# A new order for the 32 tiles of a first projection, and first attention scores inside its last tile

### What does this kernel compute?

```python
def _layer(x, norm_w, w_in, qk_gain_q, qk_gain_k, rpb, conv_w, a_log, dt_bias, dn_norm_w, w_out):
    h = _rmsnorm(x, norm_w)
    proj = jnp.einsum('bld,de->ble', h, w_in)
    aq, ak, av, az, dq, dk, dv, dz, b_f, a_f, b_b, a_b = _split_proj(proj)
    heads = lambda t, n: t.reshape(B, L, n, -1)
    aq = _rmsnorm(heads(aq, NA_HEADS), qk_gain_q)
    ak = _rmsnorm(heads(ak, NA_HEADS), qk_gain_k)
    attn = _neighbourhood_attention(aq, ak, heads(av, NA_HEADS), rpb) * jax.nn.silu(az)
    qkv = jax.nn.silu(_centred_depthwise_conv(jnp.concatenate([dq, dk, dv], axis=-1), conv_w))
    dq, dk, dv = jnp.split(qkv, 3, axis=-1)
    dq, dk, dv = _l2norm(to_bhld(dq)), _l2norm(to_bhld(dk)), to_bhld(dv)
    ...                       # gates, a gated delta rule in both directions, norm, silu(dz)
    y = jnp.einsum('ble,ed->bld', jnp.concatenate([attn, delta], axis=-1), w_out)
    return x + y
```

### What was edited?

IN_ORDER gets another order in each of its four columns. By kind: column 0 was az, av, dv, dq, aq, ak, dk, dz and ends in aq, ak, dz, dk now; columns 1 and 2 were dv, dq, aq, ak, av, dk, az, dz and are az, dv, dq, aq, ak, av, dk, dz; column 3 was dv, dq, aq, ak, dk, dz, av, az and is dk, dv, dq, dz, aq, ak, az, av. Tile n goes to bank pair (n + 1) mod 3 instead of n mod 3. GpSimd's squares of convolved tiles are written one step later, ahead of the weights of that step. The scores of the first attention step come between the two halves of tile 31, its maxima into the last step of VectorE in the projection, and its exponentials into ScalarE's. Their buffers are placed earlier (the probabilities of pair 0 in X), and the loading of the decays waits for the Silu of tile 30, the last one that has one.

```diff
-for _c, _rows in enumerate([(12, 8, 24, 16, 0, 4, 20, 28), (24, 16, 0, 4, 8, 20, 12, 28), (24, 16, 0, 4, 8, 20, 12, 28),
-                            (24, 16, 0, 4, 20, 28, 8, 12)]):
+for _c, _rows in enumerate([(12, 8, 24, 16, 0, 4, 28, 20), (12, 24, 16, 0, 4, 8, 20, 28), (12, 24, 16, 0, 4, 8, 20, 28),
+                            (20, 24, 16, 28, 0, 4, 12, 8)]):
...
+    place_in = lambda n: slot((n + 1) % 3)
...
     def pe_inproj(e, w):
...
             if normed(n - 2):
                 normed_sum(n - 2)
+            if n == N_INPROJ - 1:
+                NA.sring.until[:] = [[(p_y, N_INPROJ - 3)], [(p_y, N_INPROJ - 2)]]
+                pe_scores(e, w, NA, na_operands, na_pairs[0])
             if 0 < n < N_INPROJ:
-                pe_half(e, w, n, slot(n % 3)[:, halves[1]], 1, I_.H, I_.Lo, ready).then_inc(*w_used.up(n))
+                pe_half(e, w, n, place_in(n)[:, halves[1]], 1, I_.H, I_.Lo, ready).then_inc(*w_used.up(n))
...
     def dve_inproj(e, w):
...
             if n == 4:
                 gates_3()
+            if n == N_INPROJ - 1:
+                for j in range(2):
+                    dve_tops(e, w, NA, na_table, na_pairs[0], j)
             m = n - 2
             if normed(m):
...
     def act_inproj(e, w):
...
+            if n == N_INPROJ:
+                for j in range(2):
+                    act_exps(e, w, NA, na_pairs[0], j)
             m = n - 1
...
     def pool_inproj(e, w):
...
+        def squares_small(m):
+            w.wait_ge(p_sqh, m)
+            e.tensor_tensor(I_.sql[:], I_.t1[:], I_.sqh[:].bitcast(F), SUB).then_inc(*p_sql.up(m))
+
         for n in steps_in:
+            if normed(n - 2) and conved(n - 2):
+                squares_small(n - 2)
             if n >= 1 and n + 2 < N_INPROJ:
                 pool_weights(e, w, n + 2)
-            if normed(n - 1):
-                w.wait_ge(p_sqh, n - 1)
-                e.tensor_tensor(I_.sql[:], I_.t1[:], I_.sqh[:].bitcast(F), SUB).then_inc(*p_sql.up(n - 1))
+            if normed(n - 1) and not conved(n - 1):
+                squares_small(n - 1)
             if n == N_INPROJ - 5:
                 na_small(e, w, 0, "q")
                 na_small(e, w, 0, "k")
...
         def P(self, i, j):
+            if self.bias and i == 0:
+                return X[:, j, :]
             return self.T.P[j][i % len(self.T.P[j])]
...
     def pe_na(e, w):
-        NA.sring.until[:] = [[(p_y, N_INPROJ - 2)], [(p_y, N_INPROJ - 1)]]
-        NA.tring.until[:] = [[(p_y, N_INPROJ - 3)], [(p_y, N_INPROJ - 3)], aside.until[0]]
+        NA.tring.until[:] = [[(p_y, N_INPROJ - 1)], [(p_y, N_INPROJ - 1)], aside.until[0]]
...
     def sp_delta_early(e, w):
         w.wait_ge(p_y, N_INPROJ - 1)
-        w.wait_ge(p_silu, N_INPROJ - 1)
+        w.wait_ge(p_silu, N_INPROJ - 2)
```

More of the change, by code:

```diff
@@ L242, in build @@
     beta, G = (beta_G[:, 64 * i:64 * i + 64].rearrange("p (t h) -> p t h", t=8) for i in range(2))
+    N_ = Tiles()
+    N_.nmx = [sb(gates, [128, 2]) for _ in range(4)]
+    N_.sums, N_.parts = sb(gates, [128, 16]), sb(gates, [128, 16])
     pre = ExitStack()
@@ L264, in attention_buffers @@
         T.PT = [[sb(st, [128, pair_keys, 256]) for _ in range(2)] for _ in range(2)]
-        T.nmx = [sb(st, [128, 2]) for _ in range(4)]
-        T.sums, T.parts = sb(st, [128, 16]), sb(st, [128, 16])
         T.diag, T.scale = sb(st, [128, 2, 4, 128]), sb(st, [128, 512])
@@ L275, in build @@
     D_.k = [sb(early, [128, L], side="right") for _ in range(2)]
-    N_ = Tiles()
     with ExitStack() as st:
@@ L543, in gate_products @@
                     r = slice(32 * (k % 4), 32 * (k % 4) + 32)
-                    m = e.matmul(slot(2)[r, h], I_.wgs[:, k, :], X[:, k, h], start=k < 4, stop=k >= 4)
+                    m = e.matmul(slot(0)[r, h], I_.wgs[:, k, :], X[:, k, h], start=k < 4, stop=k >= 4)
             m.then_inc(*p_gate.up("parts"))
@@ L606, in pe_inproj @@
                         w.wait_ge(p_lo, (k, 0))
-                        mm3(e, slot(0)[:, halves[0]], (hi[:, tok[k]], lo[:, tok[k]]),
+                        mm3(e, place_in(0)[:, halves[0]], (hi[:, tok[k]], lo[:, tok[k]]),
                             (I_.H[:, k, halves[0]], I_.Lo[:, k, halves[0]]), k == 0, k == KC - 1)
-                    pe_half(e, w, 1, slot(1)[:, halves[0]], 0, I_.H, I_.Lo, lambda k: [(p_lo, (k, 0))])
+                    pe_half(e, w, 1, place_in(1)[:, halves[0]], 0, I_.H, I_.Lo, lambda k: [(p_lo, (k, 0))])
                     for k in range(KC):
                         w.wait_ge(p_lo, (k, 1))
-                        m = mm3(e, slot(0)[:, halves[1]], (hi[:, tok[k]], lo[:, tok[k]]),
+                        m = mm3(e, place_in(0)[:, halves[1]], (hi[:, tok[k]], lo[:, tok[k]]),
                                 (I_.H[:, k, halves[1]], I_.Lo[:, k, halves[1]]), k == 0, k == KC - 1)
@@ L616, in pe_inproj @@
                 elif n > 1:
-                    pe_half(e, w, n, slot(n % 3)[:, halves[0]], 0, I_.H, I_.Lo, ready)
+                    pe_half(e, w, n, place_in(n)[:, halves[0]], 0, I_.H, I_.Lo, ready)
             if n == 4:
@@ L712, in dve_inproj @@
                         w.wait_ge(store_ev[m % 4], old)
-                e.tensor_tensor(y_of(m), slot(m % 3), I_.rs[:], MUL).then_inc(*p_y.up(m))
+                e.tensor_tensor(y_of(m), place_in(m), I_.rs[:], MUL).then_inc(*p_y.up(m))
                 if m == 0:
@@ L769, in act_inproj @@
         w.wait_ge(p_gate, "parts")
-        act(e, gate_parts, slot(2), ACT.Copy).then_inc(*p_g4.up(0))
+        act(e, gate_parts, slot(0), ACT.Copy).then_inc(*p_g4.up(0))
         def factor(out, n, scale, eps):
@@ L963, in group_at, with pe_scores @@
             return g
+    def pe_scores(e, w, S, operands, u):
+        (qh, ql), (kh, kl), _, ready = operands(u)
+        places = [S.sring.take((u.i, j), [(S.top if S.bias else S.exp, (u.i, j))]) for j in range(2)]
+        for _, before in places:
+            for s, key in before:
+                w.wait_ge(s, key)
+        for s, key in ready:
+            w.wait_ge(s, key)
+        a = tok[u.t]
+        for c in u.banks:
+            b = slice(c, min(u.nk, c + 512))
+            k = slice(u.k0 + b.start, u.k0 + b.stop)
+            for x, (q, kk) in enumerate(((qh, kh), (qh, kl), (ql, kh))):
+                for j in range(2):
+                    r = rows_of(j)
+                    m = e.matmul(places[j][0][:, b], q[r, a], kk[r, k], start=x == 0, stop=x == 2)
+                    if x == 2 and c == u.banks[-1]:
+                        m.then_inc(*S.score.up((u.i, j)))
     def pe_attention(e, w, S, operands, aside, beside=lambda i: None):
@@ L970, in pe_attention @@
         n = len(pairs)
[L972 to L989, removed]
         def turn_bank(key, until):
@@ L1036, in pe_attention @@
         for i in range(n + 4):
-            if i < n:
-                scores(pairs[i])
+            if i < n and not (S.bias and i == 0):
+                pe_scores(e, w, S, operands, pairs[i])
             if 0 <= i - 1 < n:
@@ L1064, in copy_ready, with act_exps @@
         w.wait_ge(S.turn, (u.i, c0, j))
+    def act_exps(e, w, S, u, j):
+        T, pairs = S.T, S.pairs
+        b = S.P(u.i, j)[:, 0:u.nk]
+        k = u.i - len(T.P[j])
+        if k >= 0:
+            w.wait_ge(S.turn, pairs[k].last + (j,))
+        if u.i >= 8:
+            w.wait_ge(S.part, u.i // 4 - 2)
+        w.wait_ge(S.neg, (u.i, j))
+        src = b if S.bias else S.sring[u.i, j][:, 0:u.nk]
+        column = 4 * j + u.i % 4
+        e.activation(b, src, ACT.Exp, bias=T.nmx[(2 * u.i + j) % 4][:, 0:1],
+                     accum_out=S.sums(u.i // 4, T.sums)[:, column:column + 1]).then_inc(*S.exp.up((u.i, j)))
     def act_attention(e, w, S, aside, beside=lambda i: None):
@@ L1074, in copies @@
                 act(e, to, src, ACT.Copy).then_inc(*S.copy0.up((u.i, c0)))
[L1076 to L1087, removed]
         for i in range(n + 4):
-            if i < n:
-                exps(pairs[i], 0)
-                exps(pairs[i], 1)
+            if i < n and not (S.bias and i == 0):
+                act_exps(e, w, S, pairs[i], 0)
+                act_exps(e, w, S, pairs[i], 1)
             beside(i)
@@ L1113, in pool_attention, with dve_tops @@
                             S.sums(g, S.T.parts).unsqueeze(2).to_broadcast([128, 8, 128]), MUL).then_inc(*S.diag.up(g))
+    def dve_tops(e, w, S, before, u, j):
+        T, pairs = S.T, S.pairs
+        p, nmx = S.sring[u.i, j][:, 0:u.nk], T.nmx[(2 * u.i + j) % 4]
+        w.wait_ge(S.score, (u.i, j))
+        if u.i >= 2:
+            w.wait_ge(S.exp, (u.i - 2, j))
+        if S.bias:
+            b = S.P(u.i, j)[:, 0:u.nk]
+            k = u.i - len(T.P[j])
+            if k >= 0:
+                w.wait_ge(S.turn, pairs[k].last + (j,))
+            table_, ready = before(u, j)
+            for s, key in ready:
+                w.wait_ge(s, key)
+            e.tensor_tensor_reduce(b, p, table_[:, u.b0:u.b0 + u.nk], 1.0, NEG, ADD, MAX,
```

(17 more changed lines are left out.)

### Where does the old version spend its time?

How to read it: one execution, slowest core, us unless ns; L and a number is a source line. 1 busy time by engine, 2 the same in 40 slices (tenths; PEclk the granted TensorE clock), 3 DMA queues, 4 the chain that set the end, 5 groups by cost and what they waited for, 6 DMA issues and landing times.

```text
span 2580.1 us, 33373 instructions
## 1 busy us (share of the span) xinstructions
PE 2451.8 (95%) x12995; PEld 1977.1 (77%) x12995; DVE 1675.4 (65%) x2284; ACT 1127.4 (44%) x1867; POOL 917.7 (36%) x627
## 2 busy tenths in 40 slices
PE   8999998987879999999999999899999999999997
PEld 6788876666768888888888787666687888888885
DVE  6565665766566865665687738677567665566876
ACT  5544445644444433332344534566444332333443
POOL 2333241576015565555200045311346555551000
PEclk9999998998789999999999999899999999999999
DMA  4222406343135233323764233100251323329443
GB/s 163 86 91 103 162 33 228 103 158 108 61 122 173 65 107 107 113 93 104 267 217 137 69 128 103 41 9 1 94 151 53 115 94 103 119 87 329 125 135 104
DMA packets 136284, 300.64 MB, mean 117 GB/s; under 512 B 30272, under 2 KB 30656, under 8 KB 136000
## 3 DMA queue, kind: packets, MB, share of 16 engines
q1 hardware_dynamic: 136128, 298.52, 34.4%
HBM read 220.80 MB, written 77.66 MB: 116 GB/s over the span
## 4 chain that ended last, share of the span: by engine, by line
PE 74%; DVE 11%; ACT 5%; POOL 5%; issue 2%; DMA 1%; SPq 1%; DVEq 0%; ACTq 0%; POOLq 0%
PE ps L380 20%; PE ps L381 20%; PE ps L382 20%; ACT t L396 4%; PE ps L1003 2%; PE ps L987 2%; PE ps L1023 2%; POOL t L2776 1%; DVE t L669 1%; POOL t L1479 1%; POOL t L2784 1%; POOL t L1476 1%; DVE t L730 1%; DVE t L1137 1%; ACT t L1086 1%
## 5 line engine op out<-in xcount | busy, mean ns | idle before, releaser
L396 ACT ACTIVATE t<-t 128x512 fp32r<-128x512 f32 (+5 forms) x1176 | 771.5, 696 | 1111.5 <-PE ps L382 660.2
L380 PE MATMUL ps<-t 128*128 128x512 f32 (+1 forms) x2778 | 1088.9, 392 | 27.4 <-DVE t L649 8.7
L381 PE MATMUL ps<-t 128*128 128x512 f32 (+1 forms) x2778 | 1081.2, 389 | 0.0
L382 PE MATMUL ps<-t 128*128 128x512 f32 (+1 forms) x2778 | 1081.1, 389 | 0.0
L380 PEld LDWEIGHTS ps<-t 128*128 128x128 f32 x2778 | 523.9, 189 | 143.8 <-issue 17.7
L381 PEld LDWEIGHTS ps<-t 128*128 128x128 f32 x2778 | 524.0, 189 | 109.2 <-issue 2.6
L382 PEld LDWEIGHTS ps<-t 128*128 128x128 f32 x2778 | 523.7, 189 | 108.5
L2776 POOL TENSOR_TENSOR t<-t 128x512 fp32r<-128x512 f32 x280 | 417.9, 1497 | 355.1 <-ACT t L396 355.1
L483 POOL TENSOR_TENSOR t<-t 128x1024 fp32r<-128x1024 f32 x80 | 199.9, 2502 | 577.6 <-ACT t L396 577.6
L2504 DVE TENSOR_TENSOR t<-ps,t 128x512 f32<-128x512 f32 x200 | 136.8, 687 | 201.8 <-PE ps L382 201.7
L396 ACT ACTIVATE t<-ps 128x512 f32<-128x512 f32 (+4 forms) x314 | 159.8, 538 | 133.3 <-PE ps L1627 43.0
(11 more groups left out here) (199 smaller groups left out, 2349.1 us busy)
## 6 DMA issues: line engine op xcount, KB each, us to landing
t<-in_wts_dram SPq DMA_DIRECT2D x172, 512.0 KB, 3.5
t<-g_d SPq DMA_DIRECT2D x148, 256.0 KB, 2.7
g_d<-t SPq DMA_DIRECT2D x144, 256.0 KB, 2.1
t<-in_wts_dram SPq DMA_DIRECT2D x110, 256.0 KB, 5.0
t<-pj SPq DMA_DIRECT2D x39, 512.0 KB, 5.6
pj<-t SPq DMA_DIRECT2D x32, 512.0 KB, 2.7
t<-in_xT_dram SPq DMA_DIRECT2D x32, 256.0 KB, 6.7
x_d<-t SPq DMA_DIRECT2D x32, 256.0 KB, 4.2
```

Of the source, the lines that this page charges most:

```text
L380: e.matmul(out, ah, bh, start=start, stop=False, skip_group_check=goes_on)
L381: e.matmul(out, ah, bl, start=False, stop=False, skip_group_check=goes_on)
L382: return e.matmul(out, al, bh, start=False, stop=stop, skip_group_check=goes_on)
L396: return e.activation(out, in_, fn, scale=scale)
```

### How long did it take before?

| what | value |
|---|---|
| median of 3 runs | 2583.44 us |
| the profiled execution's own time | 2581.91 us |
| its span | 2580.1 us |
| TensorE busy | 2451.8 us (95%) |
| VectorE busy | 1675.4 us (65%) |
| ScalarE busy | 1127.4 us (44%) |
| GpSimd busy | 917.7 us (36%) |
| TensorE busy in the first 440 us | 412.05 us |

### Faster or slower?

The edit hardly moved the run time (+0.19%).

The changed kernel is slower, by a little: 2588.26 us median of 20 runs (2583.96 to 2595.19) against 2583.47 us of 20 runs of the kernel before; the ratio is 1.0019 with a 95% interval of 1.0011 to 1.0027, which is 4.9 us. Forecast was 2577 us. The profiled execution has a span of 2588.7 us (2580.1 before). Single executions of either kernel differ by 10 us, so in the traces I go by marks inside the projection, and for the total by the ratios.

The account below looks back on a forecast made before the run. TensorE was taken to set the pace in the first projection. From 2583.4 us, 2.8 came off for waits and clock there and 3.5 for the seam with its clock: about 2577 us, range 2571 to 2583.

Parts of the forecast that it names:

- the band within 0.3%: Whole kernel: a time within 0.3% of the kernel before, given a chance of 0.59.
- the new order costs tiles 24 and 26 a wait of 2.2 us each: First projection, tiles 24 and 26: normalised tile two ahead, Silu between; 0.9 us plus 1.28 table load, about 2.2 each.
- The way to lose that the forecast named: Tiles 24 to 26: maxima delay the last tile, and two late chains stall 5 us each; ends near 2586 us.
- the first dk, at tile 7, waits 2.2 us: First projection, tile 7: normalised tile two ahead, Silu between; 0.9 us plus a 1.28 us table load, about 2.2.
- GpSimd's new loop changes the sequence in one place only: Near the projection's end: squares fall behind the split of the first attention's query and key; counted as nothing.
- the wait of 4.9 us at tile 28 goes, with its clock: First projection: squares' waits total 8.4 us against 9.3, and 1.9 us of lost clock returns; 2.8 us gained.
- the seam between projection and attention brings 3 us, and 0.5 for clock: Projection to attention: first scores, maxima and exponentials move into the last tile; 3 us counted, plus 0.5 for clock.
- the forecast's own limit: At the seam: VectorE waits for decay rows, landing only 1 to 2.5 us sooner, so 3 us counted, not 5.

### Why was the prediction wrong?

The forecast was 2577 us, 6 us less than before, with a range of 2571 to 2583; measured were 2588.26 us, 4.9 us more by the ratio (1.0019). The result lies in the band within 0.3% that had the chance of 0.59, but on the other side of the kernel before and outside the range.

**The main cause** is a wait that the forecast did not have. The new order puts dk, dv and dq side by side (tiles 24, 25, 26). TensorE turns (transposes) dv and dk in the same step, into the same spare bank pair, and ScalarE's copy of the first stands behind the Silu of dq, which waits for VectorE's convolution of dq. TensorE stood still for 7.64 us, and its next eight transposes ran at 1.94 us instead of 1.03. With nothing changed but that copy put ahead of the Silu, the transposes waited 1.21 us and the sum of tile 26's squares 1.42 us, the granted clock of the stretch 1.00 instead of 0.89, and the kernel took 2581.17 us, a ratio to the kernel before of 0.9984: 9 us less than the changed kernel by the ratios, of the 11.3 us that the forecast was off. With the new order but without the moved scores the loss was all there (1.0024); with the moved scores but the old order none was seen (0.9998). The wait has a second part: GpSimd's new loop made it 7.64 us and not 3.62, and with the loop as before the ratio was 1.0001.

**Forecast: the new order costs tiles 24 and 26 a wait of 2.2 us each for the small parts of their squares, and nothing else there.** This was the step that failed. I followed one chain only, the squares to the sum, and took the tile two ahead as its cause. Tile 24 did wait for it, 0.87 us, less than forecast; tile 26 did not wait at all, since the transposes had taken the time already (with the copy put ahead it waited 1.42 us). The second user of the spare bank pair, the transposes, was not followed: their wait for ScalarE stood in the sum at nothing and measured 7.64 us. The way to lose that the forecast named, two late chains in a row at tiles 24 to 26 that stall TensorE 5 us each and end near 2586 us, was the right place with another chain: one stall, and not of a sum.

**Forecast: the first dk, at tile 7, waits 2.2 us.** It waited 4.14 us (2.60 before, at tile 6), and the clock of its stretch was 0.96 instead of 1.00. The forecast had it shorter than before, and it came out longer: a Silu tile in between does not relieve the chain. ScalarE made the Silu of tile 6 once VectorE had scaled that tile, behind the factor of tile 4, and then loaded its table again (1.28 us), so that the logarithm for tile 5's factor began at 112.16 us and not at 108.62.

**Forecast: GpSimd's new loop changes the sequence in one place only, and that counts for nothing.** The place was right, the nothing was not: this is the second step that failed. The split of the attention's query and key ran beside the convolution of tile 26: four multiply-adds of VectorE took 9.27 us instead of 5.25. With GpSimd's loop as before the wait was 3.62 us instead of 7.64 and the ratio 1.0001. So 4.02 us of the wait are this split's, and the other 3.62 are there without it.

**Forecast: the wait of 4.9 us at tile 28 goes, with its clock; net of the other waits that is 2.8 us.** It went; the waits for squares fell from 9.3 to 6.9 us in all. The 7.64 us took more than that back.

**Forecast: the seam between projection and attention brings 3 us, and 0.5 for clock.** The first transposes of the attention did come nearer to the end of the projection, 5.4 us behind the start of its last matmul instead of 9.0. But the forecast's own limit, the rows of decays that VectorE needs, held harder than it was priced: they came into use 20.0 us behind that matmul and not 20.5, so that 0.5 us was to be had, not 1 to 2.5, and the scores had added 0.96 us in front. The last tile is av now. Its scaling stands on VectorE behind the factor of the last key, TensorE waits 3.10 us for it before it can turn the tile, and every load of the seam waits for the store of that tile. VectorE's wait for the decays grew from 1.62 to 5.90 us (in the new order without the moved scores it was 1.70 us, with the decays used at 436.18 us against 435.82), and TensorE then waited 5.93 us for VectorE instead of 1.66. With the old order the rest of the change gave a ratio of 0.9998 (0.9985 to 1.0011), so no gain was seen, though the interval alone leaves room for the forecast 3 us.

**What adds up, and what does not.** Inside the projection the last matmul came 9.9 us later. Of that, 10.0 are the new wait with its slow stretch (7.64, 0.9 in the transposes, some 1.5 in the seven or eight matmuls behind them at 0.43 instead of 0.23 us each), 2.4 the waits at tile 7 (1.54) and 24 (0.87), 0.96 the scores, 1.0 the transposes of a tile that used to stand behind tile 31, and 6.3 us are to be taken off for the old wait at tile 28 (4.92, and 1.4 for seven matmuls at 0.43 us). Another 1.6 are the eight matmuls behind tile 7's wait, at 0.43 us each, where before none were slow. That makes 9.7. At the end of these two executions 8.6 of the 9.9 us are left (spans of 2588.7 and 2580.1 us), by the ratio of all runs 4.9: of the changed kernel an execution slower than its median was profiled (2590.45 against 2588.26 us), of the kernel before a faster one (2581.91 against 2583.47). What becomes of the other 1.3 us is not shown. Why the kernel with the copy put ahead ends 4 us under the kernel before, though its last matmul of tile 31 started at 410.17 us and not at 405.95, is not settled either: single profiled executions differ in granted clock behind the same waits (1.00 or 0.96 from 115 to 162 us with the old order of tiles), and the marks are from one execution each.

### What carries over to other kernels?

When the order of tiles changes, follow every shared buffer through every engine's fixed program, not only the chain that waited before: a short copy that frees a bank pair must not stand behind work that waits for something longer. Before counting a gain at a seam, look what else lands there: here VectorE's work ahead of a load was done 4.6 us sooner, the load's rows were used 0.4 us sooner, and the rest became waiting; with that load put first another wait, of 8.8 us, came for the loads that had moved behind it, and the kernel took 2595.43 us. An engine's order "that stays the same but for one place" can still put two engines side by side that slow each other.

### What did the runs show of the hardware?

- VectorE's multiply-add with two inputs from SBUF (128 x 1024, float32) took 1.28 to 1.29 us alone and 3.29 to 3.31 us beside a subtraction of GpSimd on SBUF. A multiplication by a column (one input), just in front of them and beside another such subtraction, took 1.58 us instead of 0.75. GpSimd's two subtractions took 6.17 us instead of 4.70.
- Behind the same wait the clock was not the same in each execution: after 4.9 us at tile 28 the stretch had 0.96 in two kernels, with five intervals of 0.43 us between matmuls, and 0.93 in a third, with twelve.
- Behind the wait of 7.64 us matmuls of 512 columns came every 0.43 us and then every 0.23 us, the lower and the higher of the clock's two levels (1.2 and 2.4 GHz); full speed was there again from 370.4 us.
